# Splitting each core's thirty-two tokens into two runs of sixteen, half a sequence apart

### What does this kernel compute?

```python
S = S * w_t - sa * (kk_t * a_t) + v_t * k_t          # recurrence over all tokens
o = S @ r_t                                          # then group norm, gate, w_rwkv_out
h = h + (gate_a * y_a + gate_b * y_b) @ w_o
...
q = (rmsnorm(h) @ w_q).reshape(T, 8, 2, 128)         # 8 heads, two halves
s = einsum('thcd,hcnd->thcn', q, sub_keys)
top_s, top_i = top_k(s, 16)
best_s, best_c = top_k(top_s[0][:, None] + top_s[1][None, :], 16)
e = i1 * 128 + i2                                    # 16 experts per head and token
act = gelu(einsum('td,ted->te', x, expert_u[e]))
y = einsum('te,ted->td', softmax(best_s) * act, expert_v[e])
```

### Which lines change?

A core now owns chunk 8 and chunk 16 of its frame (32 tokens still, half a sequence apart). Everything behind the recurrence is done in two passes of 16 tokens. Pass 0 needs only the state after chunk 8, so its stack goes beside the first group, its group norm ahead of the second group's recurrence, and its output projection, query and scores between the steps of that recurrence. Pass 1 follows behind. The 128 partitions of a pass are 16 tokens by 8 heads, so that a pass gathers 16 rows of `expert_u` and 16 of `expert_v`; both together gather as many as before. A matmul of the branch, output and query projections still holds 32 columns as its weights, of which 16 serve, and is done once for each pass. Of the pairs of weight rows that both passes need (14, of 1 MB), 8 are loaded a second time, for want of room. The ring of gathered rows has 12 slots, not 16. The gather waits for the end of the recurrence, since its ring lies over the recurrence's buffers. The convolution's projection now holds the weights still and moves the tokens. The cut diff:

```diff
-OWN = T2 - TO
+PASSES = 2
+OWN_CHUNKS = (NCH // 2, NCH - 1)
...
-    return TX - TO * (core + 1)
+    return TX // 2 - CH * (core + 1)
...
-        SLOTS = 16
+        SLOTS = 12
...
+        once = list(part_of("conv", 4)) + list(part_of("gates", 8)) + [O["branch"], O["branch"] + 1]
+        HALF_ORDER = ((0, 1), (1, 0))
+        in_pass = [[BRANCH2, BRANCH2 + 1] + list(part_of("out", 4)) + [O["query"] + 4 * half + n for half in HALF_ORDER[p] for n in range(4)]
+                   for p in range(PASSES)]
+        first_slots = (0, 1, 0, 1) + (2, 3, 4, 5, 6, 0, 1, 7) + (9, 8) + (2, 3, 4, 5, 6, 0, 1, 7, 9, 8, 2, 3, 4, 5)
+        again = [BRANCH2, BRANCH2 + 1, O["out"], O["out"] + 1] + [O["query"] + n for n in range(4)]
+        own_loads = list(zip(once + in_pass[0] + again, first_slots + (1, 7, 9, 8, 1, 7, 9, 8)))
...
@@ gpsimd @@
             for n in range(2 * PICKS):
-                if n % TOPK == 0 and n < PICKS:
-                    pool.wait_ge(experts_known, n // TOPK + 1)
+                p, values, k = n // (2 * TOPK), n // TOPK % 2, n % TOPK
+                if values == 0 and k == 0:
+                    pool.wait_ge(experts_known, p + 1)
+                    pool.wait_ge(state_ready, NCH)
                 if n >= SLOTS:
                     old = n - SLOTS
-                    if old < PICKS:
-                        pool.wait_ge(dots_done, old + 1)
-                    else:
-                        pool.wait_ge(values_used, old - PICKS + 1)
+                    pool.wait_ge(values_used if old // TOPK % 2 else dots_done, old // (2 * TOPK) * TOPK + old % TOPK + 1)
...
@@ tensor @@
+            state_out(0)
             apply_power(1, 0, 2)
+            group_mean(0)
             apply_power(1, 1, 3)
             apply_power(1, 0, 3)
+            group_spread(0)
+            conv_branch()
...
+            mix_branch(0)
...
+            recur(8)
+            stack_turn(1)
+            out_layer(0, range(4))
+            recur(9)
+            stack_grams(1)
+            out_layer(0, range(4, KD))
+            recur(10)
+            stack_first(1)
+            turn_out(0)
+            recur(11)
+            stack_apply(1, 0)
+            stack_second(1)
+            query_half(0, 0)
+            recur(12)
+            stack_apply(1, 1)
+            stack_third(1)
+            token_sums(0)
+            query_half(0, 1)
+            recur(13)
...
+            recur(15)
+            stack_effects(1)
+            scores(0)
+            state_out(1)
+            repeat_rows(0)
+            group_mean(1)
+            group_spread(1)
+            pe.wait_ge(tail_copied, 3)
+            mix_branch(1)
+            turn_merged(1)
+            out_layer(1, range(KD))
+            turn_out(1)
+            query_half(1, 0)
+            token_sums(1)
+            query_half(1, 1)
+            turn_query(1)
+            scores(1)
+            repeat_rows(1)
+            expert_values(0)
+            add_rows()
+            expert_values(1)
...
@@ vector @@
+            select_halves(0)
+            gather_out(1)
+            group_diff(1)
+            select_pairs(0)
+            group_gain(1)
+            group_variance(1)
+            soften(0)
+            group_finish(1)
+            merge(1)
+            copy_merged(1)
+            expert_dots(0, 0, 2)
+            add_residual(1)
+            expert_dots(0, 2, 4)
+            token_mean(1)
+            token_root(1)
+            expert_dots(0, 4, 6)
+            copy_query(1)
+            expert_dots(0, 6, 8)
+            select_halves(1)
+            select_pairs(1)
+            expert_dots(0, 8, 12)
+            weigh(0)
+            expert_dots(0, 12, 16)
+            soften(1)
+            weigh(1)
+            expert_dots(1, 0, 10)
+            weigh(2)
+            expert_dots(1, 10, TOPK)
+            weigh(3)
```

More of the change, by code:

```diff
@@ L104, in shape_constants @@
     put("eyetok", (i[:, None] % TO == np.arange(TO)[None, :]) * 1.0)
+    put("eyepass", np.concatenate([(i[:, None] % CH + CH * n == np.arange(TO)[None, :]) * 1.0 for n in range(PASSES)], 1))
     put("iota", np.broadcast_to(np.arange(TOPK), (P, TOPK)) * 1.0)
@@ L461, in bass_transformer_pair, with places @@
[L461 to L465, removed]
+        def places(start, stop):
+            at[0] = start
+            return stop
+        alpha_at = ends_at - 12 * T2
+        sub_keys = carve(alpha_at, 2, 8, P)
+        end = places(alpha_at + 2 * TW, ends_at)
+        score = room(2, NE)
+        cand = room(1, TOPK, TOPK)
+        part = room(2, QUARTER)
@@ new lines, in bass_transformer_pair @@
+        assert at[0] <= end
+        end = places(ends_at + PAIR * TW, ends_at + 8 * T2)
+        best = room(2, TOPK)
+        best_i = room(2, TOPK)
+        best_u = room(2, TOPK).bitcast(U32)
+        assert at[0] <= end
+        end = places(slot7_at + PAIR * TW, NBIG)
+        sel_eq = room(2, TOPK, TOPK)
+        assert at[0] <= end
+        x5 = carve(x_own_at, KD, 2 * TO)
+        query_rows = carve(x_own_at + KD * 2 * TO, 2, QUARTER)
+        out_rows = query_rows[:, 0, :]
+        end = places(late_at, late_end)
@@ L624, in tile_split @@
             return n % RING
[L627 to L633, removed]
+        R_AT = (0, P, 2 * P, HD)
+        G_AT = (P + HD,)
         X_RAW0, X_MIX, X_NORM2, X_NORM4 = range(4)
-        own_place, turns_of = [(0, KD)], [KD] + [0] * (len(own_slots) - 1)
-        homed = range(O["query"], O["query"] + len(query_homes))
@@ L642, in bass_transformer_pair @@
[L642 to L658, removed]
+        part_of = lambda name, n: range(O[name], O[name] + n)
@@ new lines, in bass_transformer_pair, with use_of, load_of @@
+        again = [BRANCH2, BRANCH2 + 1, O["out"], O["out"] + 1] + [O["query"] + n for n in range(4)]
+        own_loads = list(zip(once + in_pass[0] + again, first_slots + (1, 7, 9, 8, 1, 7, 9, 8)))
+        AGAIN_AT = len(once) + len(in_pass[0])
+        def use_of(o, p):
+            return own_uses.index(o, 0 if p == 0 else 1 + len(once) + len(in_pass[0])) + 1
+        def load_of(o, p):
+            return max(n for n, (pair, _) in enumerate(own_loads) if pair == o and (p > 0 or n < AGAIN_AT))
@@ new lines, in turn_of, with free_after @@
+        def turn_of(n):
+            s = own_loads[n][1]
+            return sum(1 for _, t in own_loads[:n + 1] if t == s) + (KD if s == 0 else 0)
+        def free_after(n):
+            s = own_loads[n][1]
+            before = [m for m in range(n) if own_loads[m][1] == s]
+            if not before:
+                return None
+            last = before[-1]
+            users = [use_of(own_loads[last][0], p) for p in range(PASSES)
+                     if own_loads[last][0] in (once + in_pass[0], in_pass[1])[p] and load_of(own_loads[last][0], p) == last]
+            return max(users)
@@ L1504, in stack_third @@
-            def stack_third():
-                pe.wait_ge(pow_ready[0], 20)
-                stack_product("l8t", G_L4, stack_gram(G_L4T)).then_inc(pow_sum[0], 1)
-            def stack_apply(j):
+                        rows = stack_ins[p][side(x)]
+                        mm = pe.matmul(psum[side(x), STACK_BANKS[p][1], k * HD:(k + 1) * HD], rows[:, a, :],
+                                       rho[side(x), :, tokens_of(p)] if b is None else rows[:, b, :], start=True, stop=True)
+                mm.then_inc(stack_sum, 1)
@@ new lines, in group_sum, with group_mean, group_spread, conv_branch @@
+            def group_sum(p, src, n):
+                pe.matmul(psum[:, OUT_BANK, n * 4 * CH:(n + 1) * 4 * CH], const("headones"), src[:, :, tokens_of(p)],
+                          start=True, stop=True).then_inc(gn_sum, 1)
+            def group_mean(p):
+                pe.wait_ge(o_ready, 2 * p + 1)
+                group_sum(p, o_all, 1)
+            def group_spread(p):
+                pe.wait_ge(gn_formed, 4 * p + GN_SQUARES)
+                group_sum(p, gn_s, 2)
+            def conv_branch():
+                pe.wait_ge(gate_sig, 2)
+                pe.wait_ge(cv_act, CV_OUT)
+                for k in range(4):
+                    own_rows("branch", k, BRANCH_BANKS[0], branch[:, k, :], last=3)
@@ new lines, in mix_branch, with turn_merged, out_layer @@
+            def mix_branch(p):
+                pe.wait_ge(o_ready, 2 * (p + 1))
+                for k in range(4, KD):
+                    own_rows("branch", k, BRANCH_BANKS[1], branch[:, k, :], first=4, p=p)
+            chunk = lambda v, k: v[:, k % 2, k // 2 * TO:(k // 2 + 1) * TO]
+            def turn_merged(p):
+                pe.wait_ge(merged_ready, p + 1)
+                turn_rows(merged_rows, TURNS_BANK, 0, 2).then_inc(rows_turned, 1)
+            def out_layer(p, chunks):
+                pe.wait_ge(turns_copied, merged_at(p))
+                for k in chunks:
+                    own_rows("out", k, ROWS_BANK, chunk(merged, k), p=p)
@@ new lines, in turn_out, with query_half, token_sums @@
+            def turn_out(p):
```

(139 more changed lines are left out.)

898 lines of the change are left out of this document (424 added, 474 removed).

### What does the profiler show before the change?

The page is one execution under the profiler, slowest core; times in us unless marked ns, Lnnn a source line. Parts: engine busy times, 40 slices in busy tenths (PEclk is TensorE's granted clock), DMA queues, the critical chain, the costliest instruction groups (busy, mean ns, idle before and its releaser), DMA issues.

```text
span 698.0 us, 13474 instructions; the slowest of 8 cores (689.9 to 698.0 us)
## 1 busy us (share of the span) xinstructions
PE 550.8 (79%) x4975; PEld 468.7 (67%) x4975; DVE 425.3 (61%) x757; ACT 278.2 (40%) x503; POOL 120.1 (17%) x92
## 2 busy tenths in 40 slices
PE   6999999997889999999967988979967670000655
PEld 6997988877879999999957766968846360000221
DVE  4678667668777777777768784483443128877000
ACT  6365556555545555555556563323401020001000
POOL 0000000001120000000001143170200004887650
PEclk9999999999999999999989999989978595555565
DMA  7797423632677786555631137704883704999993
GB/s 225 201 304 207 155 95 110 188 92 92 196 209 209 247 248 192 193 182 181 186 116 61 61 141 265 259 2 147 268 298 109 277 2 144 322 329 328 335 333 143
DMA packets 34078, 133.47 MB, mean 191 GB/s; under 512 B 3808, under 2 KB 5344, under 8 KB 30432
## 3 DMA queue, kind: packets, MB, share of 16 engines
q1 hardware_dynamic: 24800, 99.07, 45.0%
q0 software_dynamic: 9216, 33.56, 14.4%
HBM read 132.49 MB, written 0.13 MB: 190 GB/s over the span
## 4 chain that ended last, share of the span: by engine, by line
PE 57%; DVE 12%; issue 12%; DMA 7%; POOL 5%; ACT 4%; another core or an unknown queue 1%; DVEq 0%; POOLq 0%; SPq 0%; ACTq 0%
PE psum L861 16%; PE psum L903 7%; PE psum L919 6%; PE psum L1372 5%; POOL big L832 5%; PE psum L1218 4%; PE psum L1165 3%; DMA big<-expert_v,big 2%; DMA ring<-w_in 2%; DVE w_lo L617 2%; DMA ring<-w_ffn 2%; PE psum L1455 2%; DMA big<-expert_u,big 1%; ACT w_hi L603 1%; PE psum L1352 1%
## 5 line engine op out<-in xcount | busy, mean ns | idle before, releaser
L617 DVE TENSOR_TENSOR w_lo<-ring,w_hi 128x1024 fp32r<-128x1024 f32 x105 | 128.2, 1221 | 52.0 <-ACT w_hi L603 51.7
L603 ACT ACTIVATE w_hi<-ring 128x1024 fp32r<-128x1024 f32 x107 | 112.6, 1056 | 55.9 <-DVE big L2053 24.9
L861 PE MATMUL psum<-x_hi,w_hi 128*128 128x256 f32 (+1 forms) x368 | 106.3, 289 | 10.4 <-DVE w_lo L617 6.2
L861 PE MATMUL psum<-x_lo,w_hi 128*128 128x256 f32 (+1 forms) x368 | 105.8, 287 | 0.0
L861 PE MATMUL psum<-x_hi,w_lo 128*128 128x256 f32 (+1 forms) x368 | 105.6, 287 | 0.0
L1717 PE MATMUL psum<-big 128*32 128x256 f32 x256 | 30.9, 578 | 88.8 <-issue 72.9
L1717 PEld LDWEIGHTS psum<-big 128*32 128x32 f32 x256 | 11.8, 148 | 107.3 <-issue 106.9
L861 PEld LDWEIGHTS psum<-x_hi,w_hi 128*128 128x128 f32 x368 | 71.5, 194 | 13.0 <-issue 12.1
L861 PEld LDWEIGHTS psum<-x_lo,w_hi 128*128 128x128 f32 x368 | 71.2, 194 | 0.7
L861 PEld LDWEIGHTS psum<-x_hi,w_lo 128*128 128x128 f32 x368 | 71.6, 194 | 0.0
L919 PE MATMUL psum<-x_hi,w_hi 128*128 128x256 f32 x192 | 57.6, 300 | 3.4 <-DVE w_lo L617 3.1
(11 more groups left out here) (372 smaller groups left out, 1078.7 us busy)
## 6 DMA issues: line engine op xcount, KB each, us to landing
ring<-w_ffn SPq DMA_DIRECT2D x66, 512.0 KB, 4.2
ring<-w_in SPq DMA_DIRECT2D x33, 512.0 KB, 4.5
own_late<-w_own SPq DMA_DIRECT2D x14, 1024.0 KB, 12.6
big<-w_own SPq DMA_DIRECT2D x13, 1024.0 KB, 7.6
big<-w_cmp SPq DMA_DIRECT2D x8, 512.0 KB, 7.2
ring<-w_out SPq DMA_DIRECT2D x8, 512.0 KB, 4.1
big<-w_rg SPq DMA_DIRECT2D x8, 320.0 KB, 5.4
hx<-x_t SPq DMA_DIRECT2D x2, 512.0 KB, 6.7
```

Of the source, the lines that this page charges most:

```text
L603: act.activation(w_hi[:, n % RING, :], ring[:, n % RING, :], ACT.Copy).then_inc(high_ready, 1)
L617: eng.tensor_tensor(w_lo[:, n % RING, :], ring[:, n % RING, :], w_hi[:, n % RING, :].bitcast(F32), ALU.subtract).then_inc(low_ready2 if n ...
L861: mm = pe.matmul(dst, w[:, slot, k * P:(k + 1) * P], x[:, k, t0:t0 + width], start=(n == 0), stop=(n == 3 * len(chunks) - 1))
```

### What were the times without the change?

| | before |
|---|---|
| time, median of 3 | 701.82 us (700.98 to 701.99) |
| the profiled execution's own time | 700.57 us |
| its span (slowest core, number 6) | 698.0 us |
| TensorE busy | 550.8 us, 79% |
| VectorE busy | 425.3 us, 61% |
| GpSimd busy | 120.1 us, 17% |
| moved by DMA | 133.47 MB, of it 33.56 MB by the gathers |
| spans of the cores | 689.9 to 698.0 us |

### What was expected?

The prediction took the gathers, with DMA queues full at 327 GB/s, to set the end: first experts 569 us, second 53 later at 622, then 70.5 and some 10, a span of 703; it predicted 704 us, between 688 and 718.

### Did it help?

New time over old: 1.0266, so slower.

The changed kernel takes 721.12 us (median of 5 executions) against 701.39 us for the kernel before (5 executions): a ratio of 1.0266, 95% interval 1.0223 to 1.0309. It is slower, by some 20 us. The ratio leaves out one of the five executions of the changed kernel, at 746.75 us, in which cores 4 and 5 had a granted clock of 0.83 against 0.87 to 0.89 on the others. The profiled execution took 725.25 us, its span 723.5 us.

What follows compares the result with a forecast made beforehand.

Steps and rivals of the forecast that it cites:

- The gathers set the end: End of the span: gathers begin at 582.8 us, keep DMA queues full at 327 GB/s, and the span ends 115 us later.
- The gather starts 14 us sooner, near 569 us: First gather: with the first run's work between the recurrence's steps, it starts near 569 us, 14 us sooner.
- the forecast's 556: First run's scores: estimated near 556 us instead of 571, after a recurrence stage lengthened by the moved matmul work.
- The chain between the last state and the first experts runs at a clock of 0.68: Between last state (535.6 us) and first expert numbers: 46 us of engines waiting for each other, at granted clock 0.68.
- The extra 4 MB cancel the lead (13 us): Beside the gathers: at least four repeated weight loads, 4 MB or 13 us at 327 GB/s, cancel nearly all the lead.
- The second experts 53 us behind the first: Second run's chain: shares VectorE and queues with dot products and gathers, giving second experts at 569 + 53 = 622 us.
- Twenty rows until then, and a dry queue of 8 us: Before the second experts: only 20 rows fetched, with weights 45 us of traffic to 614, then queues dry some 8 us.
- 70.5 us for the remaining 44 rows and 10 behind them: After the second experts: 44 rows take 70.5 us at 327 GB/s; landing, last matmuls and final norm some 10.
- The strongest way to the other side: Recurrence hides work better: gather near 560 us, second selection before 610, queues never dry, 690 us; chance of faster 0.38.

### Why the prediction missed

The forecast was 704 us (688 to 718), slower the likelier side; it came to 721 us. The direction was right, the size was not: a slowdown of 2 us was forecast and 20 were measured. Two steps failed: the lead of the first gathers (14 us forecast, 4 measured) and, on cores 4 to 7, the length of the second run's chain under the gathers (53 us forecast, 53 to 61 measured).

**The main cause.** The first gathers now start only 4 us sooner (first expert numbers at 572.8 instead of 577.0 us, median of the cores), and from them to the end it took 115 to 119 us before and takes 131 to 147 us now. The second run's experts come 50 to 61 us behind the first run's, and until then only 20 of the 64 rows can be fetched, beside 4 MB of reloaded weights. The forecast had 134 us for the stretch behind the first experts, and cores 0 to 3 took 135.5 us (median), so against the forecast they lost only the lead of the first gathers; cores 4 to 7 took 144 us.

What makes this stretch long was taken apart on cores 0 to 3, where two limits hide each other. The ring of 12 slots and the place of the dot products leave the queues idle ahead of the second selection; and the reload makes the rows and the second run's queries wait for each other. With the dot products early alone, these cores took 134 us from the first experts to the end, with the reload left out alone also 134, with both 121, against 137 for the changed kernel on the same chip. So 16 of the 19 us that they lose against the kernel before (117.6 us, on the first chip) hang on those two together. On cores 4 to 7 that is not so: 139, 142 and 135 us against 145, 10 of some 28 us. As these cores end last, both edits together brought the time from 1.022 to 1.011 of the kernel before, about half of the loss (the intervals, 1.0095 to 1.035 and 1.0048 to 1.0175, overlap, so the share is rough). What the rest hangs on no run took apart; the late signals of cores 4 to 7, told below, are in it with a share that was not measured. The reload left out is a bound and not a remedy: it computes half of the second run's queries with other weights.

The chain of waits of the slowest core shows where the lead went. Here are the start of the first group's carries (the products that bring the state through a group) and of the second recurrence, first before, then in the changed kernel:

```profile
463.26 3.72 PE psum L1444 x128
...
517.81 1.12 PE psum L1455 x16
```

```profile
470.09 3.50 PE psum L1451 x128
...
533.46 1.12 PE psum L1461 x16
```

Point by point:

- **The gathers set the end.** Right. Behind the second experts the end follows in 82 to 87 us on all eight cores, and with all sixteen dot products of the first run ahead of the second selection, which lets eight more rows be fetched before it, in 70 to 75 us.
- **The gather starts 14 us sooner, near 569 us.** This is the first step that failed: on the slowest core the first expert numbers stood at 578.1 us, 4 us ahead of the 581.7 before, and the first gather at 579.3. The forecast counted only the matmul work between the recurrence's steps; but the recurrence of the second group itself started at 533.5 us and not at 517.8. Both kernels are level when the first group's rows are turned (430.3 us). Of the 15.7 us, 6.8 lie between there and the carries, where the stack of the first run now stands between that group's steps, and 8.8 between the carries and the recurrence, where the first run's group norm and both branch projections were put. No run took these apart. From the recurrence's start to the copied scores it then took 33 us (to 566.6; 571.7 before), and the forecast's 556 leaves 38 behind 517.8: the work between the recurrence's steps cost no more than was forecast, and the late start is the whole of the miss. Ahead of the recurrence and in it TensorE pauses three times, for 3.2, 2.3 and 3.1 us (at 521.2, 528.9 and 553.1 us), with the DMA queues 98% busy or more; the kernel before has one such pause, of 4.6 us, ahead of its recurrence. What these pauses wait for the profile does not show.
- **The chain between the last state and the first experts runs at a clock of 0.68.** The row gives that for 530 to 560 us only; between 560 and 575 us the clock was 0.96. The sum does not use it.
- **The extra 4 MB cancel the lead (13 us).** Right as a price only where the queues are full. With the reload alone left out the ratio to the kernel before was 1.019, the changed kernel's on that chip 1.022: next to nothing. With the dot products already early, leaving it out took 12.5 us off cores 0 to 3 (133.9 to 121.4 us from the first experts to the end) and 3.6 us off the others. The traffic counts once nothing else leaves the queues idle.
- **The second experts 53 us behind the first.** Right on cores 0 to 3 (50 to 53 us) and short on three of the others (59 to 61 us). The chain by itself takes 42 us with no gather running; what was not foreseen is that on cores 4 to 7 TensorE's signal for a finished group of matmuls comes 6 to 13 us late when it falls into the first stretch of the gathers. On the slowest core it is 12 us late, and the second experts come 8 us behind the forecast, 61.2 us after the first.
- **Twenty rows until then, and a dry queue of 8 us.** The twenty are right: exactly 20 were issued on every core. With the second experts at 639 instead of 622 us the queues ran dry for longer; between 630 and 640 us they were a third full.
- **70.5 us for the remaining 44 rows and 10 behind them.** 84.2 us on the slowest core, 4 more.

Summed on the slowest core: 569 + 53 + 81 = 703 was forecast, 578.1 + 61.2 + 84.2 = 723.5 is the span. The three terms were short by 9, 8 and 3 us. The range, up to 718, went wrong because all three errors point the same way.

The strongest way to the other side (the gather near 560 us and the second selection before 610 us) would have needed a second chain of less than 50 us; alone, with no gather, it takes 42, with them 50 at best in the changed kernel.

Why the second run's chain is not half as long for half the tokens can be seen in both traces: the output projection of 32 tokens took 6.52 us before, that of 16 tokens 6.32 us in the changed kernel, since the weights hold 32 columns all the same and the same 256 columns stream past them. The Trainium skill, in "TensorE: Matmul & The Clock Gate", section "Back-to-back issue gap", lets the time from matmul to matmul go by the number of moving columns. The traces agree with that: as many columns, nearly the same time. The formula there for the slow clock is for a matmul by itself and would be 213 ns at 256 columns; the measured distance in this stream is 99 ns (64 records in 6.32 us). The granted clock was 0.56 and 0.58 in these two stretches, near the lower of the two levels (1.2 and 2.4 GHz). On the changed kernel's slowest core TensorE had stood still for 13.3 us ahead of this step; with no gather beside the chain it stood 1.2 us, the clock in the same step was 1.00, and it took 3.69 us: a part of what the gathers cost the second chain is paid through the clock.

How weights and rows share the DMA engines is seen on the changed kernel's core 6 between 607 and 611 us, when several loads of each kind are under way (queue, packets, MB, share):

```profile
q1 hardware_dynamic: 132, 0.97, 64.5%
q0 software_dynamic: 129, 0.47, 34.2%
```

The Trainium skill says in "DMA: Bandwidth & Descriptors", section "Queues, rings and completion order", that each DMA engine takes turns between the queues that have work for it, a packet at a time. The trace agrees: 132 packets of weight rows (q1) to 129 of gathered rows (q0), and on core 0 between 592 and 600 us 227 to 233. A packet of weights carries twice as much here (7.3 KB to 3.6 KB), so the weights get two thirds of the bytes and the gathers one third. Four pairs of 1 MB, worth 13 us alone at 327 GB/s, take some 17 us in this way (4.2 MB at 0.97 MB in 4 us, an estimate), and meanwhile the rows that the dot products wait for come at a third of the rate. The chain of waits of core 0 of the changed kernel runs through the last of these pairs:

```profile
588.15 19.46 DMA big<-w_own
```

Cores 2 and 3 show the same (18.4 and 19.1 us). On core 6, where the late signal holds the chain back first, the wait at the weights is only 2.6 us.

### What carries over to other kernels?

When a fetch is split so that its first half starts early, price the second start, not the first: the end is the second start plus all that could not be fetched ahead of it. Here the first half could run ahead by 20 rows, 32 us of traffic, while the chain to the second half took 42 us by itself and 50 to 61 us beside the traffic. Early work must not sit, in an in-order engine, in front of the step that lets the second half begin, nor share the DMA engines with weights that this step needs. Work that is moved ahead has a price where it lands: here it set the second recurrence back by 15.7 us and left 4 us of a lead of 14. And two limits that hide each other each look worthless when lifted alone (3 us each here, 16 together, on the four cores where nothing else held the chain).

### What did the runs show of the hardware?

On cores 4 to 7, on both chips, TensorE's signal behind a group of matmuls came late when it fell into the first 20 us or so of the gathers; the waiting step went on 11 to 21 us behind the first gather. In the changed kernel the merge (line 2389) of core 6 waited 15.93 us, that of core 0 only 4.02 us for the same 32 matmul records, which are of equal length on both (3.43 and 3.64 us). VectorE's record of the merge on core 0, then on core 6:

```profile
583.11 0.42 DVE L2389 TENSOR_TENSOR big<-big,psum 128x256 f32<-128x256 f32 x1 [4.02 <-PE psum L1252]
```

```profile
599.03 0.42 DVE L2389 TENSOR_TENSOR big<-big,psum 128x256 f32<-128x256 f32 x1 [15.93 <-remote]
```

The second of the 1 MB loads that wait for the same signal was also issued at 599.00 us, so it is the signal that is late and not VectorE. The delay stayed away in the run in which no gather ran beside the chain. When only the gathers were begun some 10 us later, it left the branches' step and came in the next one, the output projection's. That the gathers bring it on is shown; why only on cores 4 to 7, and whether the matmuls or only their signal were held up (their ends in the profile are modelled), stays open.
